# GpSimd makes the lower part of every third weight slab in the first layer

**Trace summary.** How to read it: one execution, slowest core, us unless ns; L and a number is a source line. 1 busy time by engine, 2 the same in 40 slices (tenths; PEclk the granted TensorE clock), 3 DMA queues, 4 the chain that set the end, 5 groups by cost and what they waited for, 6 DMA issues and landing times.

```text
span 1011.3 us, 14324 instructions
## 1 busy us (share of the span) xinstructions
PE 919.6 (91%) x6067; PEld 842.1 (83%) x6071; DVE 682.3 (67%) x775; ACT 484.7 (48%) x631; POOL 36.3 (4%) x92
## 2 busy tenths in 40 slices
PE   0599998999999699899889999998898999999995
PEld 0599986989999688799769999997887899999974
DVE  5989865878777667766677655455796655545465
ACT  2354546444443355677465334344483534443463
POOL 2111000101100000000000000000000000000000
PEclk9699999999999899899999999999899899999998
DMA  8999871899887942345339756673334456565511
GB/s 339 358 348 321 294 218 40 297 338 374 302 291 256 318 159 85 125 138 196 130 134 316 252 172 203 211 237 125 125 126 166 158 176 200 176 203 205 205 53 42
DMA packets 127810, 212.75 MB, mean 210 GB/s; under 512 B 4753, under 2 KB 98050, under 8 KB 127746
## 3 DMA queue, kind: packets, MB, share of 16 engines
q1 hardware_dynamic: 116562, 168.82, 49.2%
q0 software_dynamic: 11184, 43.01, 11.7%
HBM read 210.75 MB, written 1.06 MB: 209 GB/s over the span
## 4 chain that ended last, share of the span: by engine, by line
PE 76%; DVE 11%; ACT 5%; issue 3%; DMA 3%; SPq 0%; DVEq 0%; ACTq 0%
PE ps L566 24%; PE ps L568 23%; PE ps L567 23%; DVE w_lo L1382 3%; DVE ada_sum L1400 3%; ACT w_hi L1003 2%; DMA ada_raw<-in_ada_w 1%; DVE h_lo L1482 1%; PE ps L782 1%; DMA raw<-in_ffn_w_in 1%; DMA raw<-in_moba_w_qkv 1%; ACT yg L1045 1%; PE ps L655 1%; ACT h_hi L1039 1%; DVE yg L1477 1%
## 5 line engine op out<-in xcount | busy, mean ns | idle before, releaser
L1382 DVE TENSOR_TENSOR w_lo<-raw,w_hi 128x2048 fp32r<-128x2048 f32 x145 | 331.6, 2289 | 184.3 <-ACT w_hi L1003 184.1
L1003 ACT ACTIVATE w_hi<-raw 128x2048 fp32r<-128x2048 f32 x145 | 276.8, 1910 | 244.7 <-PE ps L568 200.7
L566 PE MATMUL ps<-h_hi,w_hi 128*128 128x256 f32 x1216 | 348.4, 287 | 10.3 <-DVE h_lo L1482 8.6
L567 PE MATMUL ps<-h_lo,w_hi 128*128 128x256 f32 x1216 | 346.5, 285 | 0.0
L568 PE MATMUL ps<-h_hi,w_lo 128*128 128x256 f32 x1216 | 346.5, 285 | 0.0
L566 PEld LDWEIGHTS ps<-h_hi,w_hi 128*128 128x128 f32 x1216 | 236.0, 194 | 13.2 <-issue 9.4
L567 PEld LDWEIGHTS ps<-h_lo,w_hi 128*128 128x128 f32 x1216 | 236.1, 194 | 1.2
L568 PEld LDWEIGHTS ps<-h_hi,w_lo 128*128 128x128 f32 x1216 | 235.8, 194 | 0.0
L566 PE MATMUL ps<-w_hi,o_hi 128*128 128x512 f32 x264 | 105.8, 401 | 3.9 <-DVE o_lo L1767 2.2
L567 PE MATMUL ps<-w_lo,o_hi 128*128 128x512 f32 x264 | 103.5, 392 | 0.0
L568 PE MATMUL ps<-w_hi,o_lo 128*128 128x512 f32 x264 | 103.5, 392 | 0.0
(11 more groups left out here) (273 smaller groups left out, 954.0 us busy)
## 6 DMA issues: line engine op xcount, KB each, us to landing
raw<-in_ffn_w_in SPq DMA_DIRECT2D x40, 1024.0 KB, 5.4
ada_raw<-in_ada_w POOLq DMA_DIRECT2D x28, 1024.0 KB, 7.5
raw<-in_ffn_w_out SPq DMA_DIRECT2D x22, 1024.0 KB, 5.7
raw<-in_w_up SPq DMA_DIRECT2D x16, 1024.0 KB, 5.3
raw<-in_w_down SPq DMA_DIRECT2D x16, 1024.0 KB, 4.9
raw<-in_moba_w_qkv SPq DMA_DIRECT2D x12, 1024.0 KB, 9.3
yg<-in_ada_w POOLq DMA_DIRECT2D x12, 1024.0 KB, 7.7
raw<-in_diff_w_qkv SPq DMA_DIRECT2D x10, 1024.0 KB, 5.1
```

Source lines behind the costliest of these rows:

```text
L566: T.matmul(out_ap, hi_s, hi_m, start=start, stop=False, skip_group_check=True)
L567: T.matmul(out_ap, hi_s, lo_m, start=False, stop=False, skip_group_check=True)
L1003: A.activation(w_hi[:, n.place], raw[:, n.raw_place], ACT.Copy).then_inc(slab_hi, 1)
L1382: V.tensor_tensor(w_lo[:, n.place], raw[:, n.raw_place], w_hi[:, n.place].bitcast(F32), ALU.subtract).then_inc(slab_lo, 1)
```

**Old kernel.**

- time, median of 3 runs: 1014.02 us (1012.82 to 1015.51)
- the profiled execution's own time: 1013.14 us
- its span in the profile: 1011.3 us
- TensorE busy: 919.6 us (91%)
- VectorE busy: 682.3 us (67%)
- ScalarE busy: 484.7 us (48%)
- GpSimd busy: 36.3 us (4%)
- mean rate of the DMA engines: 210 GB/s

**Reference program.**

```python
c_act = jax.nn.silu(c)
for i in range(DEPTH):                                   # DEPTH = 2, D = 1024, S = 256
    mod = (c_act @ ada_w[i] + ada_b[i])[:, None, :]      # ada_w[i]: 1024 x 6144
    sh_a, sc_a, g_a, sh_f, sc_f, g_f = jnp.split(mod, 6, axis=-1)
    h = rms_norm(x, norm_g[i, 0]) * (1.0 + sc_a) + sh_a
    y = moba_attention(h, w_qkv, w_o, ...)               # i = 1: diff_attention
    x = x + g_a * rms_norm(y, norm_g[i, 1])
    h = rms_norm(x, norm_g[i, 2]) * (1.0 + sc_f) + sh_f
    g, u = jnp.split(h @ ffn_w_in[i], 2, axis=-1)        # 1024 x 5632
    x = x + g_f * rms_norm((silu(g) * u) @ ffn_w_out[i], norm_g[i, 3])
```

**Modification.** In the first layer GpSimd makes 11 of the 49 lower parts: slabs 3, 6, 9 and 12 (the first slab of each later pair and of the output projection), and the gate slabs of the feed-forward chunks 2 to 8 (slabs 21, 24, ... 39). Each stands at a fixed place among GpSimd's loads of `ada_w`, ahead of one of them. VectorE leaves these out, and waits until `slab_lo` has counted GpSimd's part before it makes the part of the next slab. The second layer and the last block are as before.

```diff
--- before.py
+++ after.py
@@ -519,6 +519,13 @@
 
         @block.gpsimd
         def _(pool):
+            def split_lo(n):
+
+                pool.wait_ge(slab_hi, n.plus(1))
+                pool.wait_ge(slab_lo, n.plus(0))
+                G.tensor_tensor(w_lo[:, n.place], raw[:, n.raw_place], w_hi[:, n.place].bitcast(F32), ALU.subtract)\
+                    .then_inc(slab_lo, 1)
+
             def load_ada(m):
 
                 l, g, kp, place, _ = ADA[m]
@@ -556,6 +563,15 @@
                     pool.wait_ge(h_ready, 8)
                 elif m == ADA_GF:
                     pool.wait_ge(h_ready, 16)
+
+                if m < ADA_LATER and m % 3 == 2 and m > FIRST_MODS or m == ADA_LATER:
+                    split_lo(Slab(ATTN[0] + (m - FIRST_MODS)))
+                if ADA_LATER <= m < ADA_GA:
+                    i, kp = (m - ADA_LATER) // 5, (m - ADA_LATER) % 5
+                    if kp == 2:
+                        split_lo(Slab(FFN[0] + 6 * i + 5))
+                    if kp == 0 and i:
+                        split_lo(Slab(FFN[0] + 6 * i + 2))
                 load_ada(m)
             pool.wait_ge(o_ready, DEPTH * PAIRS)
             G.memset(qkv[:], 0.0).then_inc(diag_zero, 1)
@@ -1665,7 +1681,8 @@
                         ada(FIRST_MODS + 3 * j)
                     elif first:
                         lambda_and_decay()
-                    split_lo(n + 3)
+                    if l:
+                        split_lo(n + 3)
                     if l == 0:
                         ada(FIRST_MODS + 3 * j + 1)
                     elif j < 2:
@@ -1676,6 +1693,8 @@
                         biased(pairs + 1, 2 * j)
                         if not first:
                             heads_normalised(j)
+                    if l == 0:
+                        dve.wait_ge(slab_lo, n.plus(4))
                     if not (l and first):
                         split_lo(n + 4)
                     if l == 0 and first:
@@ -1750,12 +1769,15 @@
                     m = ADA_LATER + 5 * i
                     if last:
                         gate_row(2 * l + 1, (FF_FREE[l], MISC), (9, 11)[l])
-                    split_lo(n + 3)
+                    if l or chunk > FF_CHUNKS - 4:
+                        split_lo(n + 3)
                     if l == 0 and not last:
                         ada(m + (3 if even else 0))
                     if l and chunk <= KT // 2:
                         ada(ADA_GF + chunk - 1)
                     if not last:
+                        if l == 0:
+                            dve.wait_ge(slab_lo, n.plus(4))
                         split_lo(n + 4)
                     if chunk == FF_CHUNKS - 2:
                         gate_lo(2 * l + 1)
```

**Estimate beforehand.** TensorE was taken to bound most of the first layer, VectorE 180 to 210 us; a 0.3 to 2.6 us loss and 0 to 2.3 us given back summed to about +0.5 us: 1014.5 us, range 1010.5 to 1020.

**Outcome.** The edit cost 0.70% of the run time.

The change makes the kernel slower: 1021.90 us median (1019.43 to 1024.94, 6 runs) against 1015.53 us (1012.82 to 1016.17, 6 runs); ratio 1.0070, 95% interval 1.0052 to 1.0088. The spans of the two profiled executions are 1011.3 and 1017.6 us. The forecast of 1010.5 to 1020 us, with no change as the likeliest case, missed it.

The account below looks back on a forecast made before the run.

Parts of the forecast that it names:

- TensorE bounds most of the first layer: First layer: TensorE busy 20.97 of 21 us in attention pairs, 36.80 of 37 later in feed-forward; lighter VectorE saves nothing.
- Only the two subtractions in 180 to 210 us lie on the path: Of eleven moved subtractions of 2.289 us, only two, where VectorE is busy 26.53 of 30 us, affect the time.
- The first of them: Moved subtraction at 186.54 us: gains only if GpSimd needs under 4.25 us; at 4.6 to 6.9, loses 0.3 to 2.6.
- The estimate of two to three VectorE times: Assumed GpSimd duration of one moved subtraction, 4.6 to 6.9 us, with no row showing GpSimd at this size.
- The second: Other moved subtraction in 180 to 210 us: can start while VectorE still accumulates, giving back 0 to 2.3 us.
- Strongest way to the other side: Engines contend reading SBUF; each attention subtraction costs VectorE over its spare 2.3 us per pair, buffers late: 1020 us.
- The sum: First and second moved subtractions in 180 to 210 us together: -2 to +2.6 us, about +0.5.

**Why the prediction was wrong.**

The main cause: **VectorE and GpSimd do not work at the same time on these operations, so the change puts a subtraction of 4.6 us in the place of one of 2.29 us.** In the trace after the change a VectorE subtraction of 0.68 us took 5.11 us and ended 0.5 us behind the GpSimd subtraction beside it (201.85 to 206.57 us). The kernel before, with three GpSimd subtractions of 128 x 1536 added for which nobody waits, took 1024.36 us, a ratio of 1.0094 (1.0081 to 1.0107). The running of GpSimd alone is therefore enough for a loss of this size.

The Trainium skill, SBUF — State Buffer, section "SBUF: two separate sides", says that the two engines share a pair of SBUF ports as an exclusive lock, for VectorE operations with two SBUF inputs or in a two-port mode against a GpSimd operation that reads SBUF: whoever starts first keeps it for the whole instruction, and the other blocks fully. The traces here agree: VectorE operations that are held up end about their own length behind GpSimd's, and GpSimd's record of 4.61 us grows to 5.53 us where a VectorE accumulation of 1.28 us is still running when it begins.

Point by point (in every second feed-forward chunk TensorE waits for `o_lo`, the lower part of VectorE's accumulated sums, before it goes on; "held" is said of an operation that stands still while the other engine works):

- *TensorE bounds most of the first layer, and a lighter VectorE saves nothing there.* It saved nothing, but a VectorE that is late can cost. It does not in attention: with GpSimd's four subtractions of attention alone the kernel took 1014.50 us against 1014.7 (ratio 0.9996, 0.9987 to 1.0005), although accumulations were held there by 4.4 us (9.56 us for four of 1.28). It does in the later feed-forward chunks: that TensorE was busy 36.80 of 37 us hid that VectorE's `o_lo` reached it only just in time, with a wait of 0.2 us at each of the later ones. After the change TensorE's restarts behind `o_lo` came 3.5, 4.3 and 5.1 us later than before, 0.8 us more each time.
- *Only the two subtractions in 180 to 210 us lie on the path.* Nearly right: with these two of eleven put back, the kernel took 1015.80 us, 1.0011 (0.9999 to 1.0022), where the whole change has 1.0070.
- *The first of them loses 0.3 to 2.6 us.* The direction was right. The estimate of two to three VectorE times stood on no row; GpSimd worked 4.6 us, two VectorE times, and its record lasted 5.31 us, as VectorE's accumulation was running when it began. VectorE then waited 4.53 us for it. The Trainium skill's GPSIMD Engine Reference, section 3.1, gives 4,497 ns for an addition of this size; undisturbed the subtraction took 4.61 to 4.65 us here. With VectorE making the slabs 24, 30 and 36 again, so that of this stretch only the first subtraction was GpSimd's, the kernel was 2.8 us slower than before (1.0028, 1.0019 to 1.0038), about 1.5 us of it, by an estimate from the granted clock of 0.50 in 3 us, through TensorE's lower clock behind a longer pause.
- *The second starts while VectorE still accumulates, and gives back 0 to 2.3 us.* This step failed. It took for granted that the two engines overlap. VectorE was held 4.43 us (5.11 - 0.68) and saved 2.29 us. With VectorE making the slabs 21, 27, 33 and 39 again, so that this subtraction and its like two and four chunks later stayed with GpSimd, the kernel was 3.7 us slower than before (1.0036, 1.0023 to 1.0049): where a gain was forecast, about half of the loss.
- *Strongest way to the other side: the two engines slow each other, in the four attention subtractions, 1020 us.* The mechanism was right, but it was taken as the less likely case and set in attention, where VectorE's lag reaches nobody; that its 1020 us comes near to 1021.9 is chance. In 55 to 122 us three of the four added 7.2 us to VectorE's busy time (57.02 to 64.19 us), about what it had spare (2.3 us in each pair of heads), and TensorE was busy 65.11 us where it had been 64.85. The loss belonged to the feed-forward stretch, where VectorE was busy 26.53 of 30 us before the change.
- *The sum left out TensorE's clock.* TensorE's pauses of 0.9 and 1.6 us in this stretch became 2.1 and 2.8 us; behind the first of them the granted clock was 0.53 for 3 us, where it had been 1.00 before the change.

The chain of waits named another suspect, a load of 8.02 us that GpSimd issued behind its first subtraction. With the order of the two reversed the kernel still took 1021.51 us (1.0063, 1.0050 to 1.0076), so that the load was not what set the end.

What stays open: how the 7.1 us divide between waiting and lower clock. The clock wasn't varied by itself, and where it fell depended on the run.

**What to carry to other kernels.**

Subtractions like these, moved from VectorE to GpSimd, are not taken off VectorE if both engines read SBUF as here: price them at GpSimd's full duration against VectorE's (4.6 against 2.29 us here), unless VectorE is known to be idle or in slack for all of it. Before trusting the busy share of the engine that bounds a stretch, look for the waits of 0.2 us that tell of a second engine arriving just in time. A moved operation belongs where the lag reaches nobody, as in attention here, and there it gained nothing either (ratio 0.9996).

**What the runs showed of the hardware.**

- A GpSimd subtraction of 128 x 2048 floats takes 4.61 to 4.65 us undisturbed, and up to 5.68 us when it meets a VectorE operation that is running; its record then holds the wait. One that met none, after the change:

```profile
239.73 4.61 POOL L526 TENSOR_TENSOR w_lo<-raw,w_hi 128x2048 fp32r<-128x2048 f32 x1 [4.26 <-ACT w_hi L1019]
```

- VectorE operations with a single tensor input are held as well: an accumulation's first step, 0.74 us elsewhere, took 5.10 us beside a GpSimd subtraction (51.75 to 56.98 us):

```profile
52.44 5.10 DVE L1413 TENSOR_SCALAR ada_sum<-ada_raw,c_act 128x1024 f32<-128x1024 f32 x1
```
- Work on GpSimd that nobody waits for costs time: three subtractions of about 3.4 us each, 10.2 us together, made this kernel 9.5 us slower.
